# Modulation products moved out of the banded attention into the last three input products, and x loaded ahead of the first modulation weights

## The edit

At the start x is loaded ahead of modulation units 0 and 4; PE transposes the bias vectors before the first modulation product, and turns channel 0 of x between units 0 and 4; DVE takes the first pair only after all five tiles of x are scaled.

In both layers units 8 to 13 leave the banded attention. They are made in the direct form in the three input products behind it: 8 and 9 in the first half of group 3, 10 in its second half, 11 and 12 in the halves of group 4, 13 in the first half of group 5. The row form with its copies and small products goes. The fill of the banded attention is spread anew, and gate chunk 14 stands in step 16 where it stood in step 19. The weight order follows: the modulation units stand between the units of the input products, so that a unit of groups 4 and 5 now waits in the ring for a product of PE. DVE takes units 8 to 10 before the rope of group 3, units 11 and 12 behind it, and unit 13 in the preparation of the latent queries. PE waits for these results before groups 4 and 5 and behind group 5.

```diff
-    units += gate(0, 2) + mods(1) + gate(0, 3) + mods(3) + [("in", (3, 0), True, li)] + mods(2) + [("in", (3, 1), True, li)] + win(4) + win(5)
+    units += gate(0, 2) + gate(0, 3)
+    (third, fourth, fifth) = (win(g) for g in (3, 4, 5))
+    units += third[0:1] + mods(2) + third[1:] + mods(1) + fourth[0:1] + mods(1) + fourth[1:] + mods(1) + fifth[0:1] + mods(1) + fifth[1:]
...
-        return [[gate(10)], [branch(0), gate(11)], [branch(1)], [branch(2), mod(0)], [row(0), branch(3)], [gate(12)],
-                [branch(4), mod(1)], [branch(5), row(1)], [branch(6), mod(2)], [branch(7), row(2)], [branch(8), gate(13)], [branch(9), mod(3)],
-                [row(3)], [branch(10)], [branch(11), mod(4)], [branch(12), row(4)], [], [branch(13), mod(5)], [row(5)],
-                [gate(14)], [gate(15)], [branch(14)], [branch(15)]]
+        return [[gate(10)], [branch(0), gate(11)], [branch(1)], [branch(2)], [branch(3)], [gate(12)], [branch(4)], [branch(5)], [branch(6)],
+                [branch(7)], [branch(8)], [gate(13)], [branch(9)], [branch(10)], [branch(11)], [branch(12)], [gate(14)], [], [branch(13)], [],
+                [gate(15)], [branch(14)], [branch(15)]]
...
+            load_start()
...
-                    if li == 0 and (kind, i) == ("in", (0, 0)):
-                        load_start()
...
                     mod_rows(0, p, pair_col(p))
+                    if p == 0:
+                        turn_channels(0)
                     mod_rows(0, p + 4, pair_col(p) + 64)
...
-                    mod_pair(0)
                     pe.wait_ge(rows_in.sem, 16 * N_ROWS)
                     turn_vectors(6)
-                    turn_channels(0)
+                    mod_pair(0)
...
-                in_product(3)
+                in_product(3, behind={(1, 4): lambda: mod_between(8), (3, 4): lambda: mod_between(9), (7, 2): lambda: mod_between(10)})
                 pe.wait_ge(oev_done.sem, now(oev_done, T))
-                pe.wait_ge(b_read.sem, now(b_read, 16))
+                pe.wait_ge(mod_done.sem, now(mod_done, 7))
+                in_product(4, behind={(2, 4): lambda: mod_between(11), (7, 1): lambda: mod_between(12)})
+                pe.wait_ge(mod_done.sem, now(mod_done, 9))
+                in_product(5, behind={(2, 4): lambda: mod_between(13)})
                 pe.wait_ge(mod_done.sem, now(mod_done, 10))
-                in_product(4)
-                in_product(5)
...
+                for i in (8, 9, 10):
+                    take_direct(i)
                 rope(z[0][:, 1:T, :].rearrange("p t (n c) -> p t n c", c=32), 16, 8, c("c8"), c("s8"),
...
+                for i in (11, 12):
+                    take_direct(i)
                 ve.wait_ge(prep_act.sem, now(prep_act, 1))
...
+                take_direct(13)
                 ve.wait_ge(prep_act.sem, now(prep_act, 3))
```

More of the change, by code:

```diff
@@ L245 @@
 EARLY = 10
-DIRECT_MOD = 14
+MOD_BANK = {8: 7, 9: 5, 10: 7, 11: 3, 12: 4, 13: 7}
 def fill_order(br):
@@ L264, in fill_order @@
     for k, where in enumerate((5, 13, 21, 29) if br == 2 else (5, 13, 21, 29, 35, 41)):
-        items[where:where] = [mod(k), row(k) if at + k < DIRECT_MOD else None]
+        items[where:where] = [mod(k), None]
     if br == 2:
@@ L475, in mod_col @@
         def mod_col(i):
[L476 to L479 removed]
+            return MOD_BANK[i] * BANK if i in MOD_BANK else FILL_BANK[("mod", i)] * BANK
         def pair_col(p):
@@ L521, in build @@
         vec_t, vec_done = Signal("vectors_transposed"), Signal("vectors_ready")
-        mod_mm, (row_done, mod_t) = Signal("mod_product", 24), (Signal(n, DIRECT_MOD - 8) for n in ("mod_row_ready", "mod_transposed"))
+        mod_mm = Signal("mod_product", 24)
         ahead_done = Signal("modulation_ahead", 4)
@@ L673, in left_bank @@
             kind, q = item
-            if kind == "mod" and q >= DIRECT_MOD:
-                return mod_done, q - 3
-            return {"gate": (g_out, q + 1), "branch": (b_read, q + 1), "mod": (row_done, q - 7), "mod_row": (mod_done, q - 3)}[kind]
+            return {"gate": (g_out, q + 1), "branch": (b_read, q + 1), "mod": (mod_done, q - 3)}[kind]
         block = ctx.enter_context(nc.Block())
@@ L898, in product3 @@
                     return ins
[L900 to L909, removed]
                 def mod_rows(layer, i, c0):
@@ L941, in mod_ahead @@
                     mod_rows(li + 1, MOD_ORDER[n], ahead_col(n))
[L943 to L950, removed]
                 def turn_channels(k):
@@ L1099, in fill @@
                         pe.wait_ge(sig.sem, now(sig, count))
-                    mod_form = mod_direct if item[0] == "mod" and item[1] >= DIRECT_MOD else mod_unit
-                    {"gate": gate_chunk, "branch": branch_chunk, "mod": mod_form, "mod_row": mod_transpose}[item[0]](item[1], **part)
+                    {"gate": gate_chunk, "branch": branch_chunk, "mod": mod_direct}[item[0]](item[1], **part)
                 def attention(br, ahead=None):
@@ L1305, in _, with mod_between @@
                 pe.wait_ge(pt_done.sem, now(pt_done, 4 * T))
-                in_product(3)
+                def mod_between(i):
+                    for sig, count in {8: ((b_read, 16), (g_out, 16)), 10: ((mod_done, 5),), 11: ((z_done, 3 * T + 4),),
+                                       12: ((z_done, 3 * T + 5),), 13: ((z_done, 4 * T + 3), (mod_done, 7))}.get(i, ()):
+                        pe.wait_ge(sig.sem, now(sig, count))
+                    mod_direct(i)
+                in_product(3, behind={(1, 4): lambda: mod_between(8), (3, 4): lambda: mod_between(9), (7, 2): lambda: mod_between(10)})
                 pe.wait_ge(oev_done.sem, now(oev_done, T))
-                pe.wait_ge(b_read.sem, now(b_read, 16))
+                pe.wait_ge(mod_done.sem, now(mod_done, 7))
+                in_product(4, behind={(2, 4): lambda: mod_between(11), (7, 1): lambda: mod_between(12)})
+                pe.wait_ge(mod_done.sem, now(mod_done, 9))
+                in_product(5, behind={(2, 4): lambda: mod_between(13)})
                 pe.wait_ge(mod_done.sem, now(mod_done, 10))
-                in_product(4)
-                in_product(5)
                 def turn_crossed(b, t, src):
@@ L1649, in round_quarter @@
                         nxt[0] += 1
-                def take_row(i):
-                    sc.wait_ge(mod_mm.sem, now(mod_mm, i + 1))
-                    if i > 9:
-                        sc.wait_ge(mod_t.sem, now(mod_t, i - 9))
-                    act_(mod_row[:, i % 2, :], ps[:, mod_col(i):mod_col(i) + 256], ACT.Copy).then_inc(row_done.sem, 1)
                 def row_rms(which, t, junk):
@@ L1831, in attention @@
                         for kind, q in filling(br, i):
-                            if kind == "mod" and q < DIRECT_MOD:
-                                take_row(q)
                             if kind == "gate":
@@ L2136, in _ @@
                 now = counts(li)
-                def take_mod(i):
-                    ve.wait_ge(mod_t.sem, now(mod_t, i - 7))
-                    c0 = mod_t_col(i)
-                    tt(mod[:, 2 * i:2 * i + 2, :], ps[:, c0:c0 + 4].rearrange("p (m w) -> p m w", m=2),
-                       vcol[:, BMOD + 2 * i:BMOD + 2 * i + 2].unsqueeze(2).to_broadcast([P, 2, 2]), ALU.add).then_inc(mod_done.sem, 1)
                 def take_direct(i):
                     ve.wait_ge(mod_mm.sem, now(mod_mm, i + 1))
+                    ve.wait_ge(mod_done.sem, now(mod_done, i - 4))
                     V.transpose(mod_turned[:, 2:4, :].rearrange("p b r -> p (b r)"), ps[:, mod_col(i):mod_col(i) + 64]).then_inc(vstep.sem, 1)
@@ L2277, in mixer_norm @@
                         ts(xn0[:, t, :], x[:, t, :], st5[:, 1, t:t + 1], None, ALU.mult).then_inc(xn_done.sem, 1)
+                    take_pair(0)
                     ve.wait_ge(scl_done.sem, 1)
@@ L2387, in attention @@
                                 take_branch(q)
-                            if kind == "mod" and q >= DIRECT_MOD:
+                            if kind == "mod":
                                 take_direct(q)
-                            if kind == "mod_row":
-                                take_mod(q)
                 if li:
```

7 lines of the change are left out of this document (2 added, 5 removed).

## The program it belongs to

```python
shift1, scale1, gate1, shift2, scale2, gate2 = split(silu(cond) @ w_mod + b_mod)   # (d) @ (d, 6d), two conditions
h = rmsnorm(x, g_mix) * (1 + scale1) + shift1
z = h @ w_in                       # 2720 columns: retention | banded attention | differential | latent attention
o = [retention(z), banded_attention(z), differential_attention(z), mla_attention(z)]
x = x + gate1 * (sum(sigmoid(h @ w_gate) * (o @ w_branch)) @ w_out)
x = x + gate2 * mlp(rmsnorm(x, g_ffn) * (1 + scale2) + shift2)
```

## Baseline

| | us |
|---|---|
| median of 3 runs | 2325.38 (2324.89 to 2325.85) |
| the profiled execution | 2324.48 |
| its span, first to last instruction | 2322.4 |
| PE busy in the span | 2288.2 |
| DVE busy | 1273.2 |
| ACT busy | 927.0 |

### Profiler output for the unedited kernel

How to read it: one execution, slowest core, us unless ns; L and a number is a source line. 1 busy time by engine, 2 the same in 40 slices (tenths; PEclk the granted TensorE clock), 3 DMA queues, 4 the chain that set the end, 5 groups by cost and what they waited for, 6 DMA issues and landing times.

```text
span 2322.4 us, 40593 instructions
## 1 busy us (share of the span) xinstructions
PE 2288.2 (99%) x17116; PEld 2062.3 (89%) x17116; DVE 1273.2 (55%) x2230; ACT 927.0 (40%) x1767; POOL 748.0 (32%) x498
## 2 busy tenths in 40 slices
PE   7999999999999999999999999999999999999998
PEld 5888898888989998998988879888889899899897
DVE  4436448644336763763663473685434467547556
ACT  3435346634335331331363352555442443223223
POOL 0331221111333544544422303121113435544442
PEclk9999999999999999999999999999999999999999
DMA  9413222223242324223242142222232332222211
GB/s 317 139 57 113 83 95 81 78 74 114 97 123 73 91 91 128 73 91 123 77 138 74 39 134 86 90 67 92 74 110 83 108 91 74 75 72 77 88 60 68
DMA packets 221906, 221.62 MB, mean 95 GB/s; under 512 B 10582, under 2 KB 191390, under 8 KB 221470
## 3 DMA queue, kind: packets, MB, share of 16 engines
q1 hardware_dynamic: 212999, 193.77, 26.1%
q10 hardware_dynamic: 8727, 25.27, 3.2%
HBM read 209.90 MB, written 9.11 MB: 94 GB/s over the span
## 4 chain that ended last, share of the span: by engine, by line
PE 92%; DVE 3%; ACT 3%; issue 1%; POOL 1%; DMA 0%; SPq 0%; POOLq 0%; DVEq 0%; ACTq 0%
PE ps L897 50%; PE ps L1026 12%; PE ps L1562 11%; PE ps L1484 4%; PE ps L1167 3%; PE ps L1184 2%; PE ps L917 1%; PE ps L1128 1%; PE ps L1143 1%; PE ps L991 1%; PE ps L1113 1%; PE ps L1149 1%; PE ps L1386 1%; PE ps L908 1%; POOL w_lo L856 1%
## 5 line engine op out<-in xcount | busy, mean ns | idle before, releaser
L856 POOL TENSOR_TENSOR w_lo<-raw,w_hi 128x512 fp32r<-128x512 f32 (+1 forms) x486 | 737.8, 1548 | 1552.3 <-ACT w_hi L1634 998.2
L897 PE MATMUL ps<-h_hi,w_hi 128*128 128x320 f32 (+2 forms) x2368 | 615.1, 312 | 0.0
L897 PE MATMUL ps<-h_hi,w_lo 128*128 128x320 f32 (+2 forms) x2368 | 607.1, 309 | 0.0
L897 PE MATMUL ps<-h_lo,w_hi 128*128 128x320 f32 (+2 forms) x2368 | 606.7, 309 | 0.0
L897 PEld LDWEIGHTS ps<-h_hi,w_hi 128*128 128x128 f32 x2368 | 413.3, 188 | 7.1 <-issue 4.6
L897 PEld LDWEIGHTS ps<-h_lo,w_hi 128*128 128x128 f32 x2368 | 413.3, 188 | 0.2
L897 PEld LDWEIGHTS ps<-h_hi,w_lo 128*128 128x128 f32 x2368 | 413.0, 188 | 0.0
L1634 ACT ACTIVATE w_hi<-raw 128x2048 fp32r<-128x2048 f32 (+2 forms) x110 | 203.8, 1852 | 265.7 <-PE ps L1562 94.5
L1562 PE MATMUL ps<-w_hi,a_hi 128*128 128x512 f32 x440 | 172.3, 392 | 0.6 <-POOL w_lo L856 0.6
L2647 DVE TENSOR_SCALAR conv<-u_pad,vcol 128x642 f32<-128x642 f32 x88 | 90.1, 1024 | 150.9 <-ACT u_pad L2071 149.3
L1562 PE MATMUL ps<-w_lo,a_hi 128*128 128x512 f32 x440 | 171.3, 389 | 0.0
(11 more groups left out here) (347 smaller groups left out, 3476.3 us busy)
## 6 DMA issues: line engine op xcount, KB each, us to landing
raw<-in_w_mod SPq DMA_DIRECT2D x44, 1024.0 KB, 5.2
raw<-in_w_up SPq DMA_DIRECT2D x88, 512.0 KB, 4.9
raw<-in_w_gate SPq DMA_DIRECT2D x32, 1024.0 KB, 5.4
raw<-in_w_in SPq DMA_DIRECT2D x16, 1024.0 KB, 5.1
raw<-in_w_down SPq DMA_DIRECT2D x16, 1024.0 KB, 5.0
w_br<-in_w_branch ACTq DMA_DIRECT2D x8, 1024.0 KB, 4.9
raw<-in_w_out SPq DMA_DIRECT2D x8, 1024.0 KB, 5.0
raw<-in_w_down SPq DMA_DIRECT2D x8, 768.0 KB, 4.4
```

What stands on the lines that cost most here:

```text
L856: ins = nc.gpsimd.tensor_tensor(w_lo[part_slot(li, s)][:, c0:c1], raw[HOME[u]][:, c0:c1], w_hi[part_slot(li, s)][:, c0:c1].bitcast(F32), A ...
L897: ins = mm(out, w_at(w_hl[wi]), at_(x_hl[xi]), start=first and q == 0, stop=final and q == 2)
```

## On the chip

Change in run time: +0.44%.

The changed kernel takes 2334.70 us (2333.95 to 2335.81), beside 2325.14 us (2323.69 to 2325.85) for the kernel before on the same chip: a ratio of 1.0044, 95% interval 1.0032 to 1.0057. It is slower by 0.44%; the interval does not contain 1. The forecast was 2335.6, its range 2326 to 2340. The profiled execution after has a span of 2332.2 us, before 2322.4.

What follows compares the result with a forecast made beforehand. PE and the softmax chain were taken as nearly level in the attention, PE alone bounding the input products. 2 x (7.4 - 2.0) - 0.6 = +10.2 us on 2324.48 gives 2334.7, median 0.9 above: 2335.6; range 2326 to 2340.

Steps and rivals of the forecast that it cites:

- The bound: Banded attention: PE, busy 70.42 of 72 us, and the softmax chain are nearly level; input products are PE's without gap.
- The attention's gain: Banded attention: removing some 8.9 us of PE work shortens it by 2.0 us a layer, bounds none to 6.5.
- The input products: Input groups 3 to 5: six direct units at 1.23 us each add 7.4 us a layer, all of it counting.
- The 0.2 for the change of shape: Input products: changing the product's shape twice around a direct unit costs another 0.2 us beyond its 1.03.
- The weights: Loads for groups 4 and 5, now waiting for units 9 to 12: cost nothing, tightest spare 3.3 us.
- The waits added: DVE's take of unit 10 ahead of the rope and PE's wait for unit 13: cost nothing, 0.5 us spare.
- The start: Kernel start with x loaded first: gain 0.6 us once, range 0 to 0.9.
- (1): Rival: the attention is PE's after all, so all 8.9 us a layer come back: 2321.8 us; chance 0.08.
- (2): Rival: all of DVE's waits in the attention vanish, gain 6.5 us a layer: 2326.6 us; chance 0.13.
- (3): Rival: late weights; input-half loads take 9 us instead of 4, tightest 2 us late per layer: 2339.6 us; chance 0.09.
- (4): Rival: PE's clock falls once in each layer's attention, 2.1 us each: 2339.8 us; chance 0.05.
- (5): Rival: loading x first does nothing at the start: 2336.2 us, within the forecast's range; no chance of its own.

Runs made afterwards that it cites:

- the two one-sided cuts: Changed kernel with gate and branch chunks in their earlier steps; kernel before with branch sums one step later on DVE: attention gains 3.1 and 0.3 us.
- old_order: Changed kernel with the attention's gate and branch chunks back in the steps where they stood before: attention 68.02 us, in all 2335.12 us.
- direct_short: Changed kernel with the direct products of units 8 to 13 cut to one of eight contraction rows: input products 3 to 5 take 67.27 us, not 71.91.
- unit11_later: Changed kernel with unit 11 moved 4.2 us later in group 4: gaps of 0.43 and 1.80 us ahead of group 5, in all 2340.16 us.
- start_only: Kernel before with only the start of the change, attention and input groups 3 to 5 untouched: 2323.54 us, ratio 0.9999.
- x_first_only: Kernel before with x loaded ahead of units 0 and 4 and nothing else: first product at 26.37 us, in all 2326.06 us.
- old_order_late_sum: Changed kernel with chunks in their earlier steps and the attention's branch sums one step later on DVE: attention 63.71 us, in all 2321.19 us.
- after_late_sum: Changed kernel with only the attention's branch sums taken one step later on DVE: attentions 66.86 and 65.29 us, in all 2325.70 us.
- inside_best: Changed kernel with direct units 8 to 13 inside the attention, earlier weight order, branch sums and takes one step later; timed in rounds: 2319.75 us, 0.9981 of before.
- inside_late_sum: Changed kernel with direct units 8 to 13 inside the attention, earlier weight order, branch sums and takes one step later; executed once: 2319.46 us.

## Looking back

### Why the prediction was right, and where its steps were off

**The bound.** The step that decided the sign was the reading of the earlier trace rows: that the attention is not PE's although PE is busy 70.42 of 72 us. It held, and the two one-sided cuts show it (3.1 and 0.3 us, together 7.4). I named the loop too, "exponent, scores, value product, branch chunk, branch sum". But one reading on the way was wrong, that "the rows at 210.84 and 225.57 show waits that no PE work causes". The chain in front of both goes back to the modulation on PE: ahead of the first ACT had waited for a unit's product (L908) to copy its rows out, and a rounding of weights came next, ahead of the exponent; ahead of the second DVE's add had waited for a turning (L949), with the mask right behind it (ACT and DVE in time, before):

```profile
208.51 0.38 ACT L1656 ACTIVATE mod_row<-ps 128x256 f32<-128x256 f32 x1 [0.54 <-PE ps L908]
...
222.79 0.16 DVE L2142 TENSOR_TENSOR mod<-ps,vcol 128x4 f32<-128x4 f32 x1 [1.14 <-PE ps L949]
```

So the softmax was tied to PE before the change too, there through the modulation; with that gone the branch sum took its place. The 2.0 did not come from this reading, but its defence against the upper bound did.

**The attention's gain** was mis-sized: 2.0 forecast, 0.9 and 0.86 measured, within its bounds of 0 to 6.5. The hand calculation had the scores of 204.1, 210.84, 225.57 and 231.88 come 0.8, 1.5, 2.6 and 2.9 earlier. Taken from the attention's start they came at 203.39, 209.63, 223.39 and 229.63: 0.7, 1.2, 2.2 and 2.25 earlier. Up to there it was right within a quarter. The loss behind it I put at 0.9 for gate chunk 14 ahead of the turn; measured it is 2.25 - 0.90 = 1.35, and old_order shows that the whole re-ordering costs 2.2. Right in kind, low in size. PE's relief was 8.2 and not 8.9.

**The input products**: 7.4 forecast, 7.41 and 7.42 measured, gapless. The 0.2 for the change of shape is real, by direct_short.

**The weights**: cost of nothing was right, but the margin was thinner than I wrote. The load took 5.9 us and not the 4.0 of the earlier trace rows, POOL 3.37 and not the 4.05 of the earlier trace rows; the spare was 2.2 and not 3.3. unit11_later found the edge.

**The waits added.** Unit 13's take came at 318.86, ended by 319.29, and PE left group 5 at 319.92: 0.6 spare, 0.5 forecast. Nothing was late.

**The start**: 0.6 forecast, upper bound 0.9, measured 1.48. The step that failed is "the first input weights land last in either order", from which ACT's rounding kept its 20.17 to 22.08. They land earlier: ACT's rounding began at 20.17 before and at 19.03, 19.52 and 19.34 in the three kernels after, start_only and x_first_only. Why they land earlier no run here shows; the bytes ahead of them are the same. What differs besides is when SP issued the next loads behind them, from 7.42 us before and from 11.26 to 11.73 in those three. And x_first_only shows that my account of the start missed how much the order on PE and DVE carries.

**The rivals.** (1) falls with the change itself (8.2 us of PE's work for 0.9) and with old_order (8.6 for 3.1). (2), that all of DVE's waits vanish, describes what the change could have had with the sum moved: 7.4 us (old_order_late_sum) against its 6.5. (3) did not happen, and unit11_later shows from where it would. (4) did not happen in the attentions of the profiled execution of after, whose clock is 1.00 there with 8.9 us of waits; but after_late_sum shows that it can, at 1.57 us and not the 2.1 of the forecast. On that the Trainium skill ("TensorE: Matmul & The Clock Gate", section "A second HAM failure mode: psum-queue depth-cycling") says that frequent small pauses between groups of products can make the clock swing. The trace of after speaks against it for this attention; that of after_late_sum has one fall in one of its two attentions, and no swing to and fro. (5) is open in the medians: 1.5 us by landmarks, not told from nothing by the times.

The sum came out within 0.9 us in part by luck, since the misses partly cancel: the attention gave 2.2 less than forecast, the start 0.9 more, and the profiled execution that the sum was made against carried 1.65 us of lower clock in layer 1 that the one after did not.

### What to carry to other kernels

An engine that is busy 98% of a stretch can still be level with a chain through other engines; look whether the last releaser in the chain ended just before the engine's next start, and cut each side alone, and then both, before paying for a move. Look in the trace of the cut kernel how much the cut really took out. Work that fills waits is cheaper where the waits are (4.2 us here) than in a gapless stretch (7.4 us), even if it seems to crowd an engine there. In an engine's in-order queue, put what waits for another engine behind what that engine will soon need.

### What I had not expected of the hardware

A fall of the granted clock adds about 1.65 us at a place that another execution, or the other layer of the same one, passes with the clock at 1.00 (latent-query products: 8.31 against 6.66 for the same 40), so single differences under 2 us are read from landmarks ahead of such a place. At the start it is less clear: the first slice takes 5.92 us after at a mean clock of 0.59 (22.6 to 28.5), while before it took 5.57, with 1.00 in the row of 24.4 to 29.9. That 1.00, and the one of the first stretch in the earlier trace rows, is no reading: the trace of before holds no record of the clock ahead of 28.4 us, and a view counts 1.00 where none is. So the trace of before cannot show at which level its first slice began.

The load of a half of group 5, 0.67 MB, took between 4.4 and 6.0 us from the end of the unit that released it to ACT's start (4.4 and 5.8 in unit11_later, 5.9 and 6.0 after), where the median of two loads of that size had given 4.0; loads of 1 MB took 6.13 and 7.40 in inside_best and 6.21 in inside_late_sum. A load released in the middle of other traffic is better bounded by its slowest relatives.
